# Moving weight splits, silus and normalisations within the queues of an mLSTM mixer

## The chip, the cores and the metric

One core of a Trainium2 chip runs the whole kernel. The time is the device time of one execution in microseconds (us); lower is better. The engines are TensorE (PE; its weight loads are PEld), VectorE (DVE), ScalarE (ACT), GpSimd (POOL) and SyncE (SP, which issues the transfers). Each takes its own instructions strictly in order and waits on semaphores for the others.

## The reference

Four layers work on 256 tokens of width 1024: an attention mixer and an MLP, another attention mixer and an MLP, then an mLSTM mixer, then a sparse-attention mixer, and a final norm. The change is in the mLSTM mixer:

```python
x_in, z = jnp.split(h @ w_in, 2, axis=-1)            # 2048 channels each
conv = sum(x_pad[:, tap:tap + S] * conv_w[tap] for tap in range(4))
x_conv = silu(conv + conv_b)
q, k, v = headwise(x_conv, w_q), headwise(x_conv, w_k), headwise(x_in, w_v)   # blocks of 4
gates = concatenate([q, k, v]) @ w_if + b_if
hh = mlstm(q, k, v, input gate, forget gate)          # 4 heads of 512
hn = layer_norm(hh) * ln_w
return ((hn + skip * x_conv) * silu(z)) @ w_out
```

## The kernel before

**Weights.** All large weights stream from memory in chunks of 128 x 2048 float32 through a ring of four slots. SyncE loads a chunk into `raw`; ScalarE rounds it to `w_hi` (`round_for`, L171, instruction L158); VectorE subtracts to get the rest `w_lo` (`rest_for`, L176, instruction L162); TensorE uses both, three matmuls for each product (L192 to L194). `round_for(act, c)` and `rest_for(dve, c)` both work on chunk c + 3. A round waits until the chunk is loaded and until the chunk that had the slot has been used; a rest waits for its round; a load waits for the rest of the chunk that had its raw slot; a product waits for the rest.

```python
act.wait_ge(chunk_used, c - (RING - 1))     # in round_chunk
dve.wait_ge(hi_ready, c + 1)                # in rest_chunk
sp.wait_ge(lo_ready, c - (RING - 1))        # in load_chunk
```

**The mLSTM mixer** is the class `Mlstm`. One method for each engine writes that engine's order out by hand. Chunks c0 to c0+7 give the 16 tiles of x (two for each chunk, 128 channels x 256 tokens), c0+8 to c0+15 those of z, and eight more chunks (`o0`) form the output projection.

*x half, `for n in range(self.N_X)`.* TensorE computes the chunk (`in_whole`) and then `tiles(n - 2)` (L1583, L1591): for the two tiles made two turns earlier, the products for k into bank 4 and for v into banks 5 and 6. `tiles(n)` waits for `silu_c(n)`, for GpSimd's block matrices (`build`, L1526 to L1529, two sets of buffers), and, since bank 4 is single, for `keep_tiles(n - 1)`. Behind turns 4 and 6 and chunks 8 and 9 comes `score` (L1606). VectorE: `keep_x(n)` (L1859) copies the chunk's result from the bank with the norm's factor, and `taps(n)` (L1874) adds taps 1 to 3 of the convolution, six instructions. ScalarE: `tap0(n)` (L1741) waits for keep_x(n) and starts the convolution; `taps(n)` waits for it; `silu_c(n)` (L1747) waits for taps(n); `keep_tiles(n)` (L1751, L1755) copies k and v out of the banks; `round_for`.

*z half.* `keep_z` (VectorE, L1864) and `silu_z` (ScalarE, L1760) make the gate. The order of TensorE is: chunk 8 with `tiles(6)` between its halves, score(2), chunk 9 with tiles(7), score(3), chunk 10, sums of the forget gate, chunk 11 with `keys`, half of chunk 12, `turn(0)`, `turn(1)`, its other half, `values(0)`, `turn(2)`, `turn(3)`, half of 13, `values(1)`, the other half, half of 14, `turn_y(0, 0)` (L1660), `values(2)`, `turn_y(1, 0)`, the other half, `values(3)`, `turn_y(0, 1)`, `turn_y(1, 1)`, chunk 15, `turn_y(2, 0)`, `turn_y(3, 0)`, a wait for all of keep_z, and the output projection with `turn_y(2, 1)` and `turn_y(3, 1)` in its first chunk.

Around it: `keep(hd)` (ScalarE, L1770) copies the turned weights of a head, which `values(hd)` needs. `statistics(hd)` (VectorE, L1931 to L1937) takes mean and variance of a head's values; `root(q)` (ScalarE, L1779, a sqrt) waits for two heads of them; `normals(q)` (VectorE, L1943 to L1948: a reciprocal, nm, two y0) waits for the root, and `normal(hd)` (ScalarE, L1774: y1) for nm. `turn_y(hd, part)` waits for y0 and y1 of its head. `mix(hd, part)` (VectorE, L1955) adds the transposed y to `skip(hd)` (ScalarE, L1784); GpSimd multiplies by silu(z) (L1549); `high(hd, part)` (ScalarE, L1789) and `keep_low(hd, part)` (VectorE, L1961) split the product for the output projection, which waits for keep_low of its head.

ScalarE loads another function table (ACT_TABLE_LOAD) when it goes from sqrt to silu and back; a copy needs none.

The functions that the change touches, as they are before it:

Of the kernel before, what the change touches and what calls it, by code (L numbers as in the profile page):

```python
# [88 lines left out]
def build(nc, x, chunks, small_in, const_in, even_in, ml_in, nsa_in, fnorm_in, out):  # L89
# [64 lines left out]
    def round_chunk(act, c, lap, slot, first_lap=False):  # L154
        act.wait_ge(raw_loaded[slot], lap * 16 + 16)
        if not first_lap:
            act.wait_ge(chunk_used, c - (RING - 1))
        act.activation(w_hi[slot][:, :], raw[slot][:, :], ACT.Copy).then_inc(hi_ready, 1)  # L158

    def rest_chunk(dve, c, slot):  # L160
        dve.wait_ge(hi_ready, c + 1)
        dve.tensor_tensor(w_lo[slot][:, :], raw[slot][:, :], w_hi[slot][:, :].bitcast(F32),  # L162
                          ALU.subtract).then_inc(lo_ready, 1)
# [7 lines left out]
    def round_for(act, c):  # L171
        c += AHEAD
        if c < N_CHUNKS:
            round_chunk(act, c, c // RING, c % RING, c < RING)

    def rest_for(dve, c):  # L176
        c += AHEAD
        if c < N_CHUNKS:
            rest_chunk(dve, c, c % RING)
# [51 lines left out]
    class Norm:  # L231
# [11 lines left out]
        def act(self, act):  # L243
            act.wait_ge(self.sum_ready, 1)
            act.activation(self.ss[:, 1, :], self.ss[:, 0, :], ACT.Sqrt, scale=1.0 / D, bias=EPS)\
               .then_inc(self.std_ready, 1)
            for k in range(KT):
                if k % 2 == 0:
                    act.wait_ge(self.turned, k // 2 + 1)
                act.activation(self.h_hi[:, k, :], bank[4 + k // 2][:, (k % 2) * S:(k % 2) * S + S],  # L250
                               ACT.Copy, scale=self.gain[:, k:k + 1]).then_inc(self.hi_ready, 1)
# [1191 lines left out]
    class Mlstm:  # L1443
# [347 lines left out]
        def act(self, act):  # L1791
            c0, o0, f = self.c0, self.o0, self.forget
            self.inp.act(act, 1)
            self.before.stats.square(act, 1, self.before.added)
            self.stats.factor_act(act)
            round_for(act, c0)
            act.wait_ge(self.rows_done.sem, self.rows_done.at(1))
            act.activation(self.rows[:, :], bank[4][:, 0:S], ACT.Copy).then_inc(self.rows_kept.sem, 1)
            for n in range(self.N_X):
                self.tap0(act, n)  # L1800
                if n >= 1:
                    self.silu_c(act, n - 1)
                if n >= 2:
                    self.keep_tiles(act, n - 2)
                if n >= 1:
                    round_for(act, c0 + n)
            self.silu_c(act, 7)
            self.keep_tiles(act, 6)
            round_for(act, c0 + 8)
            self.silu_z(act, 0)  # L1810
            self.keep_tiles(act, 7)
            round_for(act, c0 + 9)
            f.act(act)
            round_for(act, c0 + 10)
            for hd in range(ML_HEADS):
                self.exp(act, hd)
            act.wait_ge(self.em_in.sem, self.em_in.at(1))
            act.activation(self.em[:, :, :], self.em[:, :, :], ACT.Exp, scale=2.0).then_inc(self.em_ready.sem, 1)
            round_for(act, c0 + 11)
            self.keep(act, 0)  # L1820
            self.keep(act, 1)
            self.skip(act, 0)
            round_for(act, c0 + 12)
            self.keep(act, 2)
            self.keep(act, 3)
            for n in range(1, 5):
                self.silu_z(act, n)
            round_for(act, c0 + 13)
            self.skip(act, 1)
            self.root(act, 0)  # L1830
            self.normal(act, 0)
            self.normal(act, 1)
            self.silu_z(act, 5)
            round_for(act, c0 + 14)
            self.skip(act, 2)
            self.high(act, 0, 0)
            self.high(act, 1, 0)
            self.skip(act, 3)
            self.silu_z(act, 6)
            round_for(act, c0 + 15)  # L1840
            self.root(act, 1)
            self.normal(act, 2)
            self.normal(act, 3)
            self.high(act, 0, 1)
            self.high(act, 1, 1)
            self.silu_z(act, 7)
            for hd, part in self.TURNS[4:]:
                self.high(act, hd, part)
            for n in range(N_G * ML_HEADS):
                round_for(act, o0 + n)  # L1850
            for g in range(N_G):
                self.out_stats.square(act, g, self.added)
# [111 lines left out]
        def dve(self, dve):  # L1964
            c0, o0, f = self.c0, self.o0, self.forget
            self.before.add(dve, 1)
            self.inp.dve(dve, 1)
            self.stats.mean(dve)
            self.stats.factor_dve(dve)
            dve.wait_ge(self.stats.step.sem, self.stats.step.at(3))  # L1970
            for t in range(TT):
                dve.tensor_scalar(self.diag[:, t, :], ident, self.stats.factor(t), None, ALU.mult).then_inc(self.diag_ready.sem, 1)
            rest_for(dve, c0)
            dve.wait_ge(self.rows_kept.sem, self.rows_kept.at(1))
            for n in range(self.N_X):
                self.keep_x(dve, n)
                if n >= 2:
                    rest_for(dve, c0 + n - 1)
                self.taps(dve, n)
            rest_for(dve, c0 + 7)  # L1980
            dve.wait_ge(self.wc_ready.sem, self.wc_ready.at(1))
            self.keep_z(dve, 0)
            rest_for(dve, c0 + 8)
            self.keep_z(dve, 1)
            rest_for(dve, c0 + 9)
            self.gates(dve)
            f.nlog_dve(dve)
            self.keep_z(dve, 2)
            dve.wait_ge(self.gate_step.sem, self.gate_step.at(7))
            f.sums_dve(dve, self.ig[:, :, :])  # L1990
            rest_for(dve, c0 + 10)
            for hd in range(ML_HEADS):
                self.lows(dve, hd)
            dve.wait_ge(self.low_ready.sem, self.low_ready.at(2 * ML_HEADS))
            dve.tensor_tensor(self.em[:, :, :], self.low[:, :, :], f.c[:, :, :].rearrange("p t h -> p h t"), ALU.subtract)\
                .then_inc(self.em_in.sem, 1)
            for hd in range(ML_HEADS):
                self.weigh(dve, hd)
            self.keep_z(dve, 3)
            self.dens(dve)  # L2000
            rest_for(dve, c0 + 11)
            self.keep_z(dve, 4)
            rest_for(dve, c0 + 12)
            self.statistics(dve, 0)
            self.statistics(dve, 1)
            rest_for(dve, c0 + 13)
            self.normals(dve, 0)
            self.keep_z(dve, 5)
            self.mix(dve, 0, 0)
            self.statistics(dve, 2)  # L2010
            self.mix(dve, 1, 0)
            self.keep_low(dve, 0, 0)
            self.keep_low(dve, 1, 0)
            rest_for(dve, c0 + 14)
            self.keep_z(dve, 6)
            self.statistics(dve, 3)
            self.mix(dve, 0, 1)
            self.mix(dve, 1, 1)
            self.normals(dve, 1)
            self.keep_low(dve, 0, 1)  # L2020
            self.keep_low(dve, 1, 1)
            rest_for(dve, c0 + 15)
            self.keep_z(dve, 7)
            for hd, part in self.TURNS[4:]:
                self.mix(dve, hd, part)
            for hd, part in self.TURNS[4:]:
                self.keep_low(dve, hd, part)
            for n in range(N_G * ML_HEADS):
                rest_for(dve, o0 + n)
                if n == N_G * ML_HEADS - 1:  # L2030
                    self.add(dve, 0)
            self.add(dve, 1)
# [621 lines left out]
    for b in range(2):  # L2654
        for g in range(GROUPS):
            n = b * GROUPS + g
# [8 lines left out]
    with stage() as tmp:  # L2665
# [18 lines left out]
        c0 = FIRST["nsa_cmp"]  # L2684
# [372 lines left out]
```

## Time and profile before

| | before |
|---|---|
| time, median of 3 runs (lowest to highest) | 1066.63 us (1066.33 to 1069.29) |
| time of the profiled execution | 1066.63 us |
| its span, first to last instruction | 1064.8 us |
| mean clock granted to TensorE | 0.986 of 2.4 GHz |
| mLSTM mixer in the span | about 617 to 805 us |
| from issue to landing of a 1024 KB chunk, median | 4.8 us |

The span is what the trace shows; 1.8 us lie around it. An engine's busy time says how full it is, not whether anything waits for it. In a timeline, instructions of one line that follow each other are merged: x6 is six instructions and the time that they took together. The brackets at the end of a row give the idle time ahead of it and who ended it. Instructions of one engine overlap by up to 0.1 us, so the distance from one start to the next is the better measure of cost.

### The profile page before, as it was taken

The page shows a single profiled execution, that of the slowest core. Times are in us where ns is not written, and L with a number is a line of the kernel's source. Part 1 is how long each engine was busy: PE and PEld are TensorE (multiplying, and loading weights), DVE is VectorE, ACT ScalarE, POOL GpSimd, SP SyncE. Part 2 cuts the span into 40 slices and gives each one's busy share as a digit, 9 for nine tenths or more (in the row PEclk, how much of TensorE's full clock was granted, in tenths as well). Part 3 has the DMA queues.
Part 4 walks back from the last instruction along what each step waited for, and adds up shares of the span by engine and source line. Part 5 has one row for each costly group of instructions (what it writes and reads, how often), then busy time and mean ns, then how long its engine had stood idle before and what let it go on. Part 6 is the DMA issues. An engine that isn't in the chain of part 4 may idle for free. (4 is left out here: it accounts for less than half of the span.)

```text
span 1064.8 us, 15094 instructions
## 1 busy us (share of the span) xinstructions
PE 1008.6 (95%) x5936; PEld 848.1 (80%) x5936; DVE 645.0 (61%) x1142; ACT 550.0 (52%) x928; POOL 123.2 (12%) x160
## 2 busy tenths in 40 slices
PE   5998999999999999999999999999898999969995
PEld 4866788888887776888888899998787999946675
DVE  4766687754456555677744557757855455367751
ACT  5586555543445776555534355558634245226651
POOL 0565000000000000000000705501301000300000
PEclk9999999999999999999999999999999999989998
DMA  9622465555535242465555533433263544000001
GB/s 339 240 79 80 158 203 193 191 191 180 189 124 204 107 158 78 138 209 175 193 198 195 198 117 119 154 124 119 80 235 138 181 150 145 2 1 2 1 1 60
DMA packets 21927, 150.38 MB, mean 141 GB/s; under 512 B 2528, under 2 KB 2656, under 8 KB 4448
## 3 DMA queue, kind: packets, MB, share of 16 engines
q1 hardware_dynamic: 21856, 149.41, 39.3%
q8 instruction: 47, 0.77, 0.3%
q14 instruction: 24, 0.20, 0.1%
HBM read 148.35 MB, written 1.05 MB: 140 GB/s over the span
## 5 line engine op out<-in xcount | busy, mean ns | idle before, releaser
L162 DVE TENSOR_TENSOR w_lo<-raw,w_hi 128x2048 fp32r<-128x2048 f32 x130 | 299.0, 2302 | 173.8 <-ACT w_hi L158 173.5
L158 ACT ACTIVATE w_hi<-raw 128x2048 fp32r<-128x2048 f32 x136 | 259.7, 1913 | 168.6 <-PE bank L194 168.6
L1166 PE MATMUL bank<-h,w_hi 128*128 128x512 f32 x512 | 181.1, 399 | 0.0
L1167 PE MATMUL bank<-h,w_lo 128*128 128x256 f32 x512 | 143.8, 281 | 0.0
L1166 PEld LDWEIGHTS bank<-h,w_hi 128*128 128x128 f32 x512 | 96.2, 188 | 24.1
L192 PE MATMUL bank<-w_hi,mlp_u_hi 128*128 128x512 f32 x256 | 101.4, 396 | 0.0
L193 PE MATMUL bank<-w_lo,mlp_u_hi 128*128 128x512 f32 x256 | 101.2, 396 | 0.0
L194 PE MATMUL bank<-w_hi,mlp_u_lo 128*128 128x512 f32 x256 | 101.2, 395 | 0.0
L1167 PEld LDWEIGHTS bank<-h,w_lo 128*128 128x128 f32 x512 | 96.7, 189 | 0.0
L192 PE MATMUL bank<-w_hi,h 128*128 128x512 f32 (+1 forms) x176 | 69.4, 394 | 6.6 <-DVE w_lo L2395 5.0
L192 PE MATMUL bank<-h,w_hi 128*128 128x256 f32 x256 | 74.8, 292 | 0.0
L193 PE MATMUL bank<-h,w_hi 128*128 128x256 f32 x256 | 72.4, 283 | 0.0
L194 PE MATMUL bank<-h,w_lo 128*128 128x256 f32 x256 | 72.3, 283 | 0.0
L193 PE MATMUL bank<-w_lo,h 128*128 128x512 f32 (+1 forms) x176 | 67.5, 384 | 0.0
L194 PE MATMUL bank<-w_hi,h 128*128 128x512 f32 (+1 forms) x176 | 67.5, 383 | 0.0
L1213 ACT ACTIVATE mlp_work<-bank 128x256 f32<-128x256 f32 x64 | 21.1, 381 | 78.1 <-PE bank L1167 78.1
L194 PEld LDWEIGHTS bank<-w_hi,mlp_u_lo 128*128 128x128 f32 x256 | 48.1, 188 | 11.6
L192 PEld LDWEIGHTS bank<-w_hi,mlp_u_hi 128*128 128x128 f32 x256 | 48.1, 188 | 11.5
L193 PEld LDWEIGHTS bank<-w_lo,mlp_u_hi 128*128 128x128 f32 x256 | 48.1, 188 | 11.4
L192 PE MATMUL bank<-h_hi_s,w_hi 128*128 128x256 f32 x192 | 55.1, 287 | 0.0
L193 PE MATMUL bank<-h_lo_s,w_hi 128*128 128x256 f32 x192 | 54.3, 283 | 0.0
L194 PE MATMUL bank<-h_hi_s,w_lo 128*128 128x256 f32 x192 | 54.3, 283 | 0.0
(400 smaller groups left out, 2059.0 us busy)
## 6 DMA issues: line engine op xcount, KB each, us to landing
raw<-in_chunks SPq DMA_DIRECT2D x136, 1024.0 KB, 4.8
xres<-in_x SPq DMA_DIRECT2D x2, 512.0 KB, 5.8
raw<-in_chunks SPq DMA_DIRECT2D x2, 512.0 KB, 7.9
out<-final_xn SPq DMA_DIRECT2D x2, 512.0 KB, 2.7
ml_z<-in_ml SPq DMA_DIRECT2D x1, 896.0 KB, 6.0
small<-in_small SPq DMA_DIRECT2D x1, 583.0 KB, 13.5
even_const<-in_even SPq DMA_DIRECT2D x1, 576.0 KB, 15.4
final_gain<-in_fnorm SPq DMA_DIRECT2D x1, 512.0 KB, 4.7
```

Of the source, the lines that this page charges most:

```text
L158: act.activation(w_hi[slot][:, :], raw[slot][:, :], ACT.Copy).then_inc(hi_ready, 1)
L162: dve.tensor_tensor(w_lo[slot][:, :], raw[slot][:, :], w_hi[slot][:, :].bitcast(F32), ALU.subtract).then_inc(lo_ready, 1)
L192: pe.matmul(dst, a_hi, b_hi, start=start, stop=False)
L193: pe.matmul(dst, a_hi, b_lo, start=False, stop=False)
L194: return pe.matmul(dst, a_lo, b_hi, start=False, stop=stop)
L1166: pe.matmul(dst[:, :], w_hi[slot][:, cols], h[:, k, :, :], start=(k == 0), stop=False)
L1167: last = pe.matmul(dst[:, 0:S], w_lo[slot][:, cols], h[:, k, 0, :], start=False, stop=(k == KT - 1))
L1213: act.activation(self.low[half], self.up_bank(n, half)[:, S:2 * S], ACT.Copy).then_inc(self.low_ready.sem, 1)
```

## The change

No instruction is added or removed; orders change on two engines. In the x half ScalarE does `silu_c(n - 1)` ahead of `tap0(n)`, and VectorE's rest in turn n is that of `c0 + n` instead of `c0 + n - 1`. In the z half ScalarE's `round_for(c0 + 12)` moves behind keep 2 and 3 and three silus, `silu_z(4)` and `skip(1)` come ahead of `round_for(c0 + 13)`, and `high(0, 1)`, `high(1, 1)` come ahead of `root(1)`. VectorE does `rest_for(c0 + 13)` between the statistics of heads 0 and 1, `keep_z(5)` ahead of `normals(0)`, and the first two `keep_low(.., 1)` ahead of `normals(1)`.

```diff
@@ Mlstm.act
             for n in range(self.N_X):
-                self.tap0(act, n)
                 if n >= 1:
                     self.silu_c(act, n - 1)
+                self.tap0(act, n)
                 if n >= 2:
                     self.keep_tiles(act, n - 2)
                 if n >= 1:
@@
             self.skip(act, 0)
-            round_for(act, c0 + 12)
             self.keep(act, 2)
             self.keep(act, 3)
-            for n in range(1, 5):
+            for n in range(1, 4):
                 self.silu_z(act, n)
+            round_for(act, c0 + 12)
+            self.silu_z(act, 4)
+            self.skip(act, 1)
             round_for(act, c0 + 13)
-            self.skip(act, 1)
             self.root(act, 0)
             self.normal(act, 0)
             self.normal(act, 1)
@@
             round_for(act, c0 + 15)
+            self.high(act, 0, 1)
+            self.high(act, 1, 1)
             self.root(act, 1)
             self.normal(act, 2)
             self.normal(act, 3)
-            self.high(act, 0, 1)
-            self.high(act, 1, 1)
             self.silu_z(act, 7)
@@ Mlstm.dve
             for n in range(self.N_X):
                 self.keep_x(dve, n)
-                if n >= 2:
-                    rest_for(dve, c0 + n - 1)
+                if n >= 1:
+                    rest_for(dve, c0 + n)
                 self.taps(dve, n)
-            rest_for(dve, c0 + 7)
             dve.wait_ge(self.wc_ready.sem, self.wc_ready.at(1))
@@
             rest_for(dve, c0 + 12)
             self.statistics(dve, 0)
+            rest_for(dve, c0 + 13)
             self.statistics(dve, 1)
-            rest_for(dve, c0 + 13)
+            self.keep_z(dve, 5)
             self.normals(dve, 0)
-            self.keep_z(dve, 5)
             self.mix(dve, 0, 0)
@@
             self.mix(dve, 1, 1)
-            self.normals(dve, 1)
             self.keep_low(dve, 0, 1)
             self.keep_low(dve, 1, 1)
+            self.normals(dve, 1)
             rest_for(dve, c0 + 15)
```

## Rows read from the trace of the kernel before

**Rows 1.** The page, busy time of each engine (share of the span), instructions.
```profile
PE 1008.6 (95%) x5936; PEld 848.1 (80%) x5936; DVE 645.0 (61%) x1142; ACT 550.0 (52%) x928; POOL 123.2 (12%) x160
```
**Rows 2.** Waits of PE, 610 to 800: us in total, times, longest.
```profile
PE bank L192 <- DVE ml_z L1864: 3.9, 1, 3.9
PE bank L1583 <- ACT ml_c L1747: 0.7, 1, 0.7
```
**Rows 3.** Timeline of PE, x half: start us, us, instruction, tiles, count.
```profile
652.04 1.02 PE L1583 MATMUL bank<-ml_c,ml_bdm 128*128 128x256 f32 x4
...
669.82 1.02 PE L1583 MATMUL bank<-ml_c,ml_bdm 128*128 128x256 f32 x4
...
685.00 1.10 PE L1583 MATMUL bank<-ml_c,ml_bdm 128*128 128x256 f32 x4
```
**Rows 4.** Timeline of DVE, turn 1 and turn 4 of the x loop.
```profile
632.95 0.69 DVE L1859 TENSOR_TENSOR ml_x<-bank,ml_rows 128x512 f32<-128x512 f32 x1
634.22 2.46 DVE L1874 SCALAR_TENSOR_TENSOR ml_c<-ml_x,small,ml_c 128x255 f32<-128x255 f32 x6 [0.58 <-ACT ml_c L1741]
...
652.24 0.69 DVE L1859 TENSOR_TENSOR ml_x<-bank,ml_rows 128x512 f32<-128x512 f32 x1 [1.68 <-PE bank L194]
652.85 2.28 DVE L162 TENSOR_TENSOR w_lo<-raw,w_hi 128x2048 fp32r<-128x2048 f32 x1
655.05 3.05 DVE L1874 SCALAR_TENSOR_TENSOR ml_c<-ml_x,small,ml_c 128x255 f32<-128x255 f32 x6
```
**Rows 5.** Timeline of ACT, the same turn 4.
```profile
652.97 0.91 ACT L1741 ACTIVATE ml_c<-ml_x,small 128x256 f32<-128x256 f32 x2 [2.99 <-DVE ml_x L1859]
653.78 0.89 ACT L1747 ACTIVATE ml_c<-ml_c,small 128x256 f32<-128x256 f32 x2
654.58 0.57 ACT L1751 ACTIVATE ml_k<-bank 128x512 f32<-128x512 f32 x1
...
655.61 1.91 ACT L158 ACTIVATE w_hi<-raw 128x2048 fp32r<-128x2048 f32 x1
```
**Rows 6.** Timeline of POOL, the first block operation of turn 4, beside a rest.
```profile
653.68 1.71 POOL L1526 TENSOR_TENSOR ml_bdm<-ml_blk_m,const 128x128 f32<-128x128 f32 x1 [3.39 <-PE bank L1591]
```
**Rows 7.** Windows: length, busy time (count) by engine, clock, DMA share, GB/s.
```profile
20.00:22.00 2.00, 0.54 (x2) 0.48 (x3) 2.00 (x2) 2.00 (x6) 0.00 (x0) 1.00 1.01 413
21.40:26.00 4.60, 4.54 (x20) 3.81 (x21) 2.83 (x6) 4.00 (x9) 0.00 (x0) 1.00 1.04 376
89.97:94.00 4.03, 4.03 (x18) 2.96 (x18) 0.00 (x0) 0.81 (x1) 3.79 (x4) 0.58 0.00 0
758.40:763.00 4.60, 4.60 (x14) 3.59 (x15) 1.51 (x4) 2.27 (x5) 2.81 (x4) 0.63 0.68 228
87.60:89.90 2.30, 0.04 (x1) 0.00 (x0) 2.30 (x5) 1.38 (x1) 2.13 (x3) 1.00 0.00 0
```
**Rows 8.** Timeline of ACT, z half.
```profile
720.86 1.70 ACT L1784 ACTIVATE ml_c<-ml_c,small 128x256 f32<-128x256 f32 x4
...
727.10 1.28 ACT L1760 ACT_TABLE_LOAD   x1
728.39 2.19 ACT L1760 ACTIVATE ml_z<-ml_z 128x512 f32<-128x512 f32 x4
```
**Rows 9.** Timeline of DVE, statistics of head 0 and y0 of two heads.
```profile
726.61 1.29 DVE L1931 BATCH_NORM_STATS2 ml_bn<-bank 128x6 f32<-128x512 f32 x2
...
735.83 1.52 DVE L1948 TENSOR_SCALAR ml_x<-bank,ml_mv,ml_rs 128x512 f32<-128x512 f32 x2
```
**Rows 10.** Timeline of PE, the first turn_y.
```profile
737.52 0.60 PE L1660 MATMUL bank<-const,ml_x 128*128 128x128 f32 x4
```
**Rows 11.** Timelines of DVE and POOL, the tail of the z half.
```profile
749.50 1.66 DVE L1955 SCALAR_TENSOR_TENSOR ml_c<-bank,small,ml_c 128x256 f32<-128x256 f32 x4
...
757.66 0.68 DVE L1864 TENSOR_TENSOR ml_z<-bank,ml_rows 128x512 f32<-128x512 f32 x1
...
750.13 2.84 POOL L1549 TENSOR_TENSOR ml_z<-ml_c,ml_z 128x256 f32<-128x256 f32 x4 [6.02 <-DVE ml_c L1955]
```

## Prediction

> **What bounds the kernel now.** I read the page first: TensorE is busy 95% of the span [rows 1], and the kernel runs for 1064.8 us inside a time of 1066.63 us. So what counts is not who is busy but where TensorE waits, and whether the new order makes it wait. The view of waits, taken for the mLSTM stage alone, is next: in 190 us TensorE waits twice, 0.7 us for a silu near its start and 3.9 us for z tile 7 at its end [rows 2]. That is all that an edit of orders can give back there, with what the clock loses after the second. The rest of the stage runs at TensorE's own pace. Then come the timelines of the four engines: they give the length of a turn of the x loop and of each step in it, and, in the second half, how far each step is ahead of TensorE.
>
> A turn of TensorE is one chunk, one tiles and in every second turn a score; two turns take 17.78 us (tiles at 652.04 and at 669.82), 8.89 each on average [rows 3]. VectorE and ScalarE run beside it with slack, because VectorE splits the chunk that ScalarE rounded a turn earlier: in a turn its rest starts straight after keep_x, and the taps follow [rows 4].
>
> **The x loop.** The edit of VectorE's loop changes which chunk is split. Before, turn n splits the chunk that ScalarE rounded in turn n-1. After, it splits the one that ScalarE rounds in the same turn, at the end of that turn's queue, and the taps of turn n stand behind it. ScalarE's round stands behind tap0(n), which waits for keep_x(n). That closes a ring through both engines: keep_x(n), tap0(n), keep_tiles(n-2), round, rest, taps(n), keep_x(n+1). No buffer gives it slack.
>
> Its length, step by step: keep_x to tap0 0.73 us (652.24 to 652.97), the two tap0 0.81 (to 653.78), keep_tiles 1.03 (654.58 to 655.61), the round 1.91 and 0.04 of handing over [rows 4, 5], the rest 2.20 (652.85 to 655.05), the taps. The six taps took 2.46 us, 0.09 of it overlapping what follows, in turn 1, and 3.05 in a turn in which GpSimd builds its blocks at the same time [rows 4]. So the ring takes 9.1 us at the least and 9.75 at the most, against TensorE's 8.89: even the lower bound is too long. silu_c(n-1) costs nothing in it: in front of tap0(n) it runs during keep_x(n); without that cover it would add 0.8 a turn.
>
> Which end? GpSimd's blocks start when TensorE has done the v products, about when the round ends. A rest that meets them holds them up: the first block operation took 1.71 us beside a rest [rows 6], and what is held falls on the taps. In the turns without a score that is nearly the whole of them, in the others half. I take 9.57, nearer the upper row. The Trainium skill (SBUF — State Buffer, section "SBUF: two separate sides") says that a VectorE operation with two SBUF inputs and a GpSimd operation that reads SBUF lock each other out for a whole instruction. The row of the held block agrees; by the rule alone the taps too would be stopped and not stretched, and the ring would sit at its upper end.
>
> Turn 1 has no keep_tiles: keep_x(1) stays at 632.95, round and rest follow, and keep_x(2) is at 632.95 + 0.73 + 0.81 + 1.95 + 2.20 + 2.85 = 641.5, where it was 636.6 (taps between the two lengths). Five turns of 9.57 put keep_x(7) at 689.3. TensorE feels this through bank 4: tiles(6) waits for keep_tiles(5), which is in ScalarE's turn 7 and ends 0.73 + 0.81 + 0.57 + 0.04 = 2.15 us after keep_x(7) begins: 691.5. It began at 685.00 [rows 3]. **Loop: +6.5 us** (9.1 a turn gives +3.6, 9.75 gives +7.4). On the way, tiles(2) waits until 653.2 where it would be reached at 651.3 (652.04 less the first wait), and tiles(4) until 672.4; those stalls of 1 to 2 us are inside the 6.5, as is the first wait of 0.7, which the earlier silu_c(0) does remove. The silu table load, 1.28 us, moves into ScalarE's wait for tap results. The moved rests also free raw slots: loads start later than before by up to 7 us, yet are used two turns later, so they cost nothing.
>
> The last stall before 691.5 is about 4.4 us. After the gap of 3.86 us at 754.5 TensorE was granted 0.63 of 2.4 GHz over 4.6 us, that is three quarters of the stretch at the 1.2 GHz level and 1.7 us lost; after one of 2.3 us at 87.6 it was 0.58 over 4.0 us; after the first wait of the kernel's start, 1.5 us between 20 and 22, it stayed at 1.00 [rows 7]. **Clock after the loop: +1.6** (0 if the stall were under 2 us).
>
> From chunk 9 on TensorE sets the pace again, keep_z(0) and round(c0+8) being done a little before they are needed: the shift stays 8.1.
>
> **The z part.** Times here are those of before, without the shift. ScalarE's round(c0+12) moves from straight behind skip(0) [rows 8] to behind keep(2), keep(3) and three silus. keep(3) ends when the table load starts, 727.10; the load, then three silus of 0.53 end at 729.98; the round ends at 731.9 (it was 724.4). TensorE does not need that chunk for long. But on VectorE rest(c0+12) stands in front of statistics(0), which began at 726.61 [rows 9]. VectorE now waits 8 us and does rest(c0+12) to 734.1, statistics(0) to 735.8 (1.7), rest(c0+13) (its round, behind silu_z(4) 0.53 and skip(1) 1.60, ends at 735.8) to 738.1, statistics(1) to 739.8, keep_z(5) to 740.4. root(0) waits for both statistics; reciprocal and nm take 0.35, so normals' y0 begin at 740.75 where they began at 735.83 [rows 9]. Each y0 or y1 takes about 0.8, so turn_y(0,0) can start at 741.7; it started at 737.52 [rows 10]. **+4.2 us** on TensorE, and the stall is long enough for the clock again: **+1.6**. The bounds: 3.7 to 4.7, since all lies on one chain of measured steps. What hid keep, silu and round before was that VectorE had its rest done by 726.7.
>
> **The tail.** VectorE's order is the same from here to the mixes, so mix(0,1) moves from 749.50 by 5.8 to 755.3. Then high(0,1) and high(1,1) come ahead of root(1), and keep_low ahead of normals(1). GpSimd begins 0.63 after the mix and takes 2.84 for its four [rows 11]: 758.8. The last high adds 0.4: 759.2. Only then the sqrt table, 1.28 like the silu table, the root 0.2 and the two small VectorE steps 0.35: 761.05. y0 1.45, rest(c0+15) 2.20, keep_z(7) 0.7: 765.4. It ended at 758.34 [rows 11]: 7.05 later, of which 5.8 is the shift. **Tail: +1.2** (0 to 2.5). Before, the highs filled the time between the root and the rest; now four GpSimd operations stand between the mixes and the root. TensorE's clock after this wait is lost as before (plus or minus 1.6). The Trainium skill (ScalarE: Activation LUTs, section "What ACT_TABLE_LOAD costs") counts about 2.66 us for a change of tables, drain included. Here a silu starts 1.29 us after its load began [rows 8]; by the page's price the tail would be 1.4 longer, an estimate from it.
>
> **Sum.** 6.5 + 1.6 + 4.2 + 1.6 + 1.2 = 15.1 us, on the profiled execution's 1066.63, which is also the median: 1081.7.
>
> **Rivals.**
> - The z part is hidden and the loop alone costs: TensorE has values(2) and half a chunk behind turn_y(0,0), but its queue is in order, which speaks against. 1066.6 + 8.1 = 1074.7 (the tail's 1.2 apart).
> - The loop is hidden and the z part alone costs, 4.2 + 1.6 + 1.2: 1073.6. It would need a ring under 8.89 us, and the smallest rows give 9.1.
> - Both waits come, the clock does not fall: 15.1 - 3.3 gives 1078.4. The two gaps above 2 us in [rows 7] speak against it.
> - Faster: keep_low ahead of normals(1) lets TensorE's last wait of 3.9 us [rows 2] close, because z tile 7 no longer queues behind them. That is worth at most 3.9 + 1.7 of clock and the first 0.7, so 1060.3. It decides only if GpSimd's four products, which the root now follows, took less time than the 1.28 us of the table load behind them; they take 2.84 [rows 11], and the loop's ring would have to be free too.
> - The change does nothing: the splits are only moved within slack, 1066.6. It needs the ring and the z chain both inside TensorE's pace.
>
> **How the numbers follow.** Both waits with clock: 0.70; loop alone 0.09; z part alone 0.07; both without clock 0.08; faster 0.04; nothing 0.02. A difference under 0.3% (3.2 us) can't be told from none. The forecast's own range is 6.5 to 7.4 and 3.6 for the loop, with the other bounds: 1077 to 1086. To leave out no more than 2 in 10 it goes down to the loop alone: 1074 to 1086.5. Slower 0.94, same 0.02, faster 0.04.
>
> **What would show it.** Right: keep_x from turn 2 to 7 spaced 9.1 to 9.75 us, "tiles" waiting for keep_tiles on ScalarE three times, the longest about 4 us at 687; VectorE idle for 8 us before a rest at the start of the statistics; TensorE waiting about 4 us at turn_y(0,0) for y0 or y1; the clock at the lower level after both; keep_z(7) about 15 us later than before. Wrong: keep_x spaced by TensorE's 7.54 and 10.24; VectorE's statistics in place at chunk 13; GpSimd's builds stretching a rest much beyond 2.3 us; a second half-clock stretch in the tail.

## The result and the profile after

| | before | after |
|---|---|---|
| median (lowest to highest) | 1066.48 us (1063.93 to 1069.29) | 1083.39 us (1080.83 to 1084.57) |
| ratio, 95% interval | | 1.0154 (1.0122 to 1.0186) |
| profiled execution: span, mean clock | 1064.8 us, 0.986 | 1080.0 us, 0.980 |

Slower by 16.9 us in the medians, 15.2 in the two spans. The code ahead of the mLSTM stage is the same in both, yet keep_x(0) begins at 629.32 us before and at 628.74 after; all shifts below are taken from that instruction on, so that 0.6 us of it does not count.

The waits of TensorE over the stage, us in total, times, longest. They stand against [rows 2]:

```profile
PE bank L1660 <- ACT ml_x L1774: 7.4, 2, 4.0
PE bank L1583 <- ACT ml_k L1751: 7.4, 4, 4.1
PE bank L192 <- DVE ml_z L1865: 1.4, 1, 1.4
```

The 0.7 us for the silu is gone, and of the 3.9 us for z tile 7 a wait of 1.4 is left; in their place are four waits for ScalarE's keep_tiles (0.2, 1.8, 1.3 and 4.1 us, at tiles(1), (2), (4) and (6)) and two for its y1 (4.0 us at turn_y(0,0), 3.5 at turn_y(2,0)). Line numbers of VectorE's methods are one higher than before.

**The loop.** VectorE's timeline (start, duration, instruction, idle time before it), the stretch from keep_x(1) to keep_x(3), then from keep_x(6) on; against [rows 4]:

```profile
632.38 0.69 DVE L1860 TENSOR_TENSOR ml_x<-bank,ml_rows 128x512 f32<-128x512 f32 x1
635.84 2.29 DVE L162 TENSOR_TENSOR w_lo<-raw,w_hi 128x2048 fp32r<-128x2048 f32 x1 [2.78 <-ACT w_hi L158]
638.05 3.05 DVE L1875 SCALAR_TENSOR_TENSOR ml_c<-ml_x,small,ml_c 128x255 f32<-128x255 f32 x6
641.03 0.68 DVE L1860 TENSOR_TENSOR ml_x<-bank,ml_rows 128x512 f32<-128x512 f32 x1
645.53 2.50 DVE L162 TENSOR_TENSOR w_lo<-raw,w_hi 128x2048 fp32r<-128x2048 f32 x1 [3.83 <-ACT w_hi L158]
647.96 2.75 DVE L1875 SCALAR_TENSOR_TENSOR ml_c<-ml_x,small,ml_c 128x255 f32<-128x255 f32 x6
650.64 0.68 DVE L1860 TENSOR_TENSOR ml_x<-bank,ml_rows 128x512 f32<-128x512 f32 x1
...
679.51 0.68 DVE L1860 TENSOR_TENSOR ml_x<-bank,ml_rows 128x512 f32<-128x512 f32 x1
684.02 2.29 DVE L162 TENSOR_TENSOR w_lo<-raw,w_hi 128x2048 fp32r<-128x2048 f32 x1 [3.83 <-ACT w_hi L158]
686.23 3.04 DVE L1875 SCALAR_TENSOR_TENSOR ml_c<-ml_x,small,ml_c 128x255 f32<-128x255 f32 x6
689.20 0.68 DVE L1860 TENSOR_TENSOR ml_x<-bank,ml_rows 128x512 f32<-128x512 f32 x1
```

From turn 2 on the same hole of 3.83 us stands before every rest (2.78 in turn 1, which has no keep_tiles): VectorE waits for the round of its own turn. keep_x no longer has an idle time in front of it: VectorE, which waited there for TensorE before, no longer does. From 641.03 to 689.20 are five turns of 9.63 us. On TensorE the longest wait stands at tiles(6), against [rows 3]:

```profile
691.44 1.05 PE L1583 MATMUL bank<-ml_c,ml_bdm 128*128 128x256 f32 x3 [4.14 <-ACT ml_k L1751]
```

It began 55.68 us after keep_x(0) before and begins 62.70 after it now: +7.0. Windows of this wait, of the 0.6 us and the 5 us behind it, then of the wait of the z half and the 4.8 us behind that (length, busy time and count by engine, granted clock, share and GB/s of transfers), against [rows 7]:

```profile
687.40:691.40 4.00, 0.00 (x0) 0.00 (x0) 2.48 (x5) 2.50 (x6) 1.60 (x4) 1.00 0.60 246
691.40:692.00 0.60, 0.56 (x3) 0.54 (x4) 0.00 (x0) 0.60 (x3) 0.00 (x0) 1.00 0.00 0
691.40:696.40 5.00, 4.96 (x25) 4.75 (x26) 2.70 (x2) 2.27 (x3) 2.42 (x2) 0.66 0.00 0
```
```profile
745.80:749.70 3.90, 0.00 (x0) 0.00 (x0) 3.76 (x11) 1.09 (x3) 0.00 (x0) 1.00 0.77 279
749.70:754.50 4.80, 4.76 (x11) 2.34 (x12) 2.09 (x4) 4.77 (x6) 1.41 (x2) 0.64 0.13 50
```

Both times the clock is 1.00 through the wait and about two thirds in the 5 us after it. By the starts of instructions this cost 1.65 us the first time (tiles(6) is 7.02 late, score(3), where the clock is whole again, 8.67) and 1.7 the second (from turn_y(0,0) to turn_y(0,1) 10.60 us, 8.90 before).

**The z half.** VectorE, from keep_z(4) to the two y0, against [rows 9]:

```profile
731.40 0.69 DVE L1865 TENSOR_TENSOR ml_z<-bank,ml_rows 128x512 f32<-128x512 f32 x1 [2.36 <-PE bank L194]
739.99 2.29 DVE L162 TENSOR_TENSOR w_lo<-raw,w_hi 128x2048 fp32r<-128x2048 f32 x1 [7.90 <-ACT w_hi L158]
742.20 1.29 DVE L1932 BATCH_NORM_STATS2 ml_bn<-bank 128x6 f32<-128x512 f32 x2
...
743.92 2.29 DVE L162 TENSOR_TENSOR w_lo<-raw,w_hi 128x2048 fp32r<-128x2048 f32 x1
746.13 1.29 DVE L1932 BATCH_NORM_STATS2 ml_bn<-bank 128x6 f32<-128x512 f32 x2
...
748.70 1.52 DVE L1949 TENSOR_SCALAR ml_x<-bank,ml_mv,ml_rs 128x512 f32<-128x512 f32 x2
```

The hole of 7.90 us is the predicted one: VectorE stands before rest(c0+12) from 732.1 to 740.0, while the values of head 0, which it should take statistics of, are ready from 733.9 on. TensorE's view, the first turn_y, against [rows 10]:

```profile
749.74 0.80 PE L1660 MATMUL bank<-const,ml_x 128*128 128x128 f32 x4 [3.96 <-ACT ml_x L1774]
```

**The tail.** ScalarE, the last high, the sqrt table and the root; in front, GpSimd's four products, against [rows 11]:

```profile
764.07 3.20 POOL L1549 TENSOR_TENSOR ml_z<-ml_c,ml_z 128x256 f32<-128x256 f32 x4 [6.02 <-DVE ml_c L1956]
```
```profile
767.30 0.42 ACT L1789 ACTIVATE ml_y_hi<-ml_z 128x256 fp32r<-128x256 f32 x1 [0.47 <-POOL ml_z L1549]
767.73 1.28 ACT L1779 ACT_TABLE_LOAD   x1
769.03 0.20 ACT L1779 ACTIVATE ml_std<-ml_var 128x4 f32<-128x4 f32 x1
```

keep_z(7) begins at 773.20 (757.66 before). Behind the later root, y1 of heads 2 and 3 comes later too, and TensorE waits for it at turn_y(2,0), where it had no wait before:

```profile
770.60 1.73 PE L1660 MATMUL bank<-const,ml_x 128*128 128x128 f32 x7 [3.46 <-ACT ml_x L1774]
```

Then come the 1.4 us for z tile 7: 3.46 + 1.40 us in this tail, where before had one wait of 3.85. The projection's first matmul begins 145.20 us after keep_x(0), 129.08 before.

### The profile page after: what moved, and what is told of

The parts are those of the page before. It is cut to its first block and busy times, and to the rows that moved or that the text cites. A ratio compares the mean times of both kernels' runs of the same rounds, so it can differ in the third digit from the quotient of the medians.

```text
span 1080.0 us, 15094 instructions
## 1 busy us (share of the span) xinstructions
PE 1014.0 (94%) x5936; PEld 852.8 (79%) x5936; DVE 646.5 (60%) x1142; ACT 551.4 (51%) x928; POOL 125.7 (12%) x160
## 5 line engine op out<-in xcount | busy, mean ns | idle before, releaser
L192 PEld LDWEIGHTS bank<-w_hi,mlp_u_hi 128*128 128x128 f32 x256 | 48.1, 188 | 11.5
## 6 DMA issues: line engine op xcount, KB each, us to landing
even_const<-in_even SPq DMA_DIRECT2D x1, 576.0 KB, 15.2
```

The source lines that it names most:

```text
L192: pe.matmul(dst, a_hi, b_hi, start=start, stop=False)
```

## The experiments

The table reads each profile at the same marks, in us after that run's own keep_x(0): tiles(6), the first matmul of the output projection, and turn_y(2,1) inside the projection's first chunk, at which the clock is whole again (in e4 some 0.3 us later). The difference in that mark is set beside the difference of the medians (each against the runs of before on the same chip).

| kernel | tiles(6) | projection | turn_y(2,1) | difference | medians | ratio (95%) |
|---|---|---|---|---|---|---|
| before | 55.68 | 129.08 | 133.53 | | | |
| after | 62.70 | 145.20 | 149.64 | +16.1 | +16.9 | 1.0154 (1.0122 to 1.0186) |
| e1 loop only | 62.73 | 138.93 | 144.01 | +10.5 | +10.5 | 1.0095 (1.0077 to 1.0113) |
| e2 z half only | 55.69 | 136.53 | 141.17 | +7.6 | +7.7 | 1.0070 (1.0051 to 1.0090) |
| e4 silu only | 54.68 | 128.09 | 133.37 | -0.2 | -0.2 | 1.0004 (0.9986 to 1.0023) |
| e10 loop, silu left | 69.85 | 144.88 | 149.31 | +15.8 | +16.1 | 1.0138 (1.0114 to 1.0162) |
| e5 rest behind taps | 54.42 | 135.18 | 139.93 | +6.4 | +6.9 | 1.0058 (1.0035 to 1.0080) |
| e6 round back | 62.76 | 143.07 | 147.85 | +14.3 | +12.6 | 1.0107 (1.0087 to 1.0127) |
| e3 tail only | 55.69 | 130.70 | 134.86 | +1.3 | +2.7 | 1.0019 (1.0004 to 1.0033) |
| e9 short tail | 54.42 | 124.50 | 127.36 | -6.2 | -6.7 | 0.9933 (0.9913 to 0.9953) |

**e1, the loop alone.** Before, with these edits:

```diff
 act: silu_c(n - 1) ahead of tap0(n)
 dve: keep_x(n)
-     if n >= 2: rest_for(c0 + n - 1)
+     if n >= 1: rest_for(c0 + n)
      taps(n)
```

> The x half as changed (silu ahead of tap0, the rest of the same turn ahead of the taps), the z half as before. Theory (ring of both engines, 9.6 us a turn): tiles(6) starts 6.5 to 7.1 us later, about 1.65 us of clock behind its wait of about 4 us, and nothing is given back: 1066.5 + 8.4 = 1074.9, with keep_x 9.6 us apart. Rival (the loop is hidden, all is lost in the z half): 1066 to 1067, keep_x 7.5 and 10.2 apart.

1075.91 us. keep_x lies 9.5 to 9.7 us apart from turn 2 on, and tiles(6) is 7.05 late: the ring is there without any edit of the z half, and nothing of it is given back. The rival is out. But the sum is 10.5 and not 8.4. The 2 us are in the clock. This run's tiles(6) and the window behind it:

```profile
690.92 2.04 PE L1583 MATMUL bank<-ml_c,ml_bdm 128*128 128x256 f32 x4 [4.00 <-ACT ml_k L1751]
```
```profile
690.90:695.90 5.00, 4.98 (x19) 4.64 (x20) 2.72 (x2) 2.25 (x3) 1.88 (x2) 0.50 0.00 0
```

With a wait as long as after's (4.00 against 4.14), the clock is already at its 1.2 GHz level when TensorE resumes, and stays there for all 5 us: 2.8 us lost up to score(3) against 1.65 in after. It fell inside the wait, whose last 0.9 us read:

```profile
690.00:690.90 0.90, 0.00 (x0) 0.01 (x1) 0.00 (x0) 0.90 (x3) 0.00 (x0) 0.51 0.01 0
```

The last wait of the stage costs 0.6 more than before in the same way.

**e2, the z half alone.** Before, with the edits of the z half and the tail.

> The z half as changed, the x half as before. Theory: turn_y(0,0) 4.1 us late, 1.65 of clock behind it, the tail 1.6: 1066.5 + 7.4 = 1073.9; with the loop alone this adds up to the whole change. Rival (z half hidden by TensorE's own work): 1066 to 1068. Rival (the two parts are not independent): the sum of the two differences is over 2 us off 16.

1073.09 us; 7.45 us to the projection, 7.6 behind it. Its waits for y1 are 7.4 us in total, 4.0 the longest, those of after. So the rival of hidden work is out. The two medians add up to 18.2, which meets the condition of the expectation's last rival (over 2 us off 16). But the waits are independent: tiles(6) is 7.05 late with the loop alone and 7.02 in after, and the z half's waits are those of after. What does not add up is the clock, which cost e1 1.8 us more than after.

**e4, the silu alone.** Before, with `silu_c(act, n - 1)` ahead of `tap0(act, n)` and nothing else.

> Before, with only silu_c(n-1) ahead of tap0(n) on ScalarE. Theory: harmless and slightly good, TensorE's first wait of 0.7 us goes (0.9 from start to start), 1065.6; nothing else moves. Rival (putting the silu first delays tap0 and so the ring): slower by up to 0.8 a turn, 1068 or more.

1065.19 us, no difference that can be told. The rival is out: from turn 3 on keep_x stays 7.5 and 10.2 us apart, as before. tiles(6) and the projection are each 1.0 earlier, as the theory has it, but turn_y(2,1) only 0.2, and the matmul behind it, at which the clock is whole again, 0.0. Its window after the last wait, whose length is that of before (3.85), reads 0.50 where [rows 7] has 0.63:

```profile
756.40:761.00 4.60, 4.59 (x11) 3.62 (x12) 1.52 (x4) 2.28 (x5) 2.80 (x4) 0.50 0.66 228
```

In this profile a gain of 1.0 us ahead of a wait was lost in the clock behind it. That the earlier wait is the reason is not shown; executions of one kernel differ by as much (below).

**e10, the ring with the silu in it.** e1 without ScalarE's edit: tap0(n), silu_c(n-1), keep_tiles(n-2), round.

> The x half with VectorE's edit alone; ScalarE keeps tap0(n) ahead of silu_c(n-1), so that silu_c stands inside the ring. Theory: a ring of 9.6 + 0.8 = 10.4 us a turn, tiles(6) 7.0 + 4.0 + about 0.7 = 11.5 us late, clock 1.65 to 2.8: 1079. Rival (what sets the turn is not this ring but TensorE or GpSimd): no change against the loop with both edits, 1075.9.

1082.15 us. keep_x(2) and keep_x(7):

```profile
646.37 0.68 DVE L1859 TENSOR_TENSOR ml_x<-bank,ml_rows 128x512 f32<-128x512 f32 x1
...
698.60 0.68 DVE L1859 TENSOR_TENSOR ml_x<-bank,ml_rows 128x512 f32<-128x512 f32 x1
```

They lie 52.23 us apart, 10.45 a turn, against 9.63: one more item of 0.8 on one engine's queue lengthens every turn by 0.8, which is what a closed ring does. The rival is out. My figure for tiles(6) was too low (11.5 against 14.2), because the first turn takes the silu and its table load as well (10.94 against 8.65) and the last has one more silu ahead of keep_tiles(5). So VectorE's edit of the loop, by itself, costs nearly as much as the whole change.

**e5, the rest behind the taps.** The whole change, with this in the loop:

```diff
-     if n >= 1: rest_for(c0 + n)
      taps(n)
+     if n >= 1: rest_for(c0 + n)
```

> The whole change, but in the x half VectorE does the taps first and then the rest of the same turn's chunk. Theory (it is the taps behind the rest that make the ring too long): the ring is 0.73 + 0.81 + 1.03 + 1.95 + 2.20 = 6.7 us, inside TensorE's 7.5, so the loop costs nothing and the silu's 0.9 is gained: 1083.4 - 7.0 - 1.65 - 0.9 = 1073.8, TensorE waits for no keep_tiles. Rival (a rest that waits for the same turn's round is too late in itself): stays near 1083, at least above 1079.

1072.29 us. VectorE still waits for the round of its own turn, but does the taps meanwhile:

```profile
636.21 0.68 DVE L1860 TENSOR_TENSOR ml_x<-bank,ml_rows 128x512 f32<-128x512 f32 x1
...
642.93 0.68 DVE L1860 TENSOR_TENSOR ml_x<-bank,ml_rows 128x512 f32<-128x512 f32 x1
...
647.45 2.29 DVE L162 TENSOR_TENSOR w_lo<-raw,w_hi 128x2048 fp32r<-128x2048 f32 x1 [0.55 <-ACT w_hi L158]
649.65 0.68 DVE L1860 TENSOR_TENSOR ml_x<-bank,ml_rows 128x512 f32<-128x512 f32 x1
...
658.89 0.69 DVE L1860 TENSOR_TENSOR ml_x<-bank,ml_rows 128x512 f32<-128x512 f32 x1 [2.43 <-PE bank L194]
```

Turns 2 and 3 take 6.72 us each, the 6.7 of the expectation, with 0.55 us left of the hole before the rest, and then keep_x waits for TensorE again. No wait for keep_tiles is left, and tiles(6) is 1.3 earlier than before. So the early rest costs nothing by itself; what costs is that the taps stand behind it.

**e6, the round back.** The whole change, with ScalarE's `round_for(act, c0 + 12)` back behind `skip(0)`.

> The whole change, with ScalarE's round(c0+12) back behind skip(0). Theory: VectorE's wait of 8 us ahead of statistics(0) goes, but rest(c0+13), which still stands between the statistics, waits for its round behind skip(1) until 734.0 in the frame of before, so statistics(1) ends at 737.9 and turn_y(0,0) starts at 739.9: its stall falls from 4.1 to about 2.3, 1.8 us less in all, 1081.6, clock loss as before. Rival (the round alone made the stall): it vanishes with its clock, 1077.6.

1078.71 us, 12.6 above its before where after stands 16.9 above: 4.3 less, where 1.8 was expected. The hole moved as foreseen, from in front of rest(c0+12) to in front of rest(c0+13):

```profile
733.40 2.29 DVE L162 TENSOR_TENSOR w_lo<-raw,w_hi 128x2048 fp32r<-128x2048 f32 x1 [0.40 <-ACT w_hi L158]
...
743.02 2.29 DVE L162 TENSOR_TENSOR w_lo<-raw,w_hi 128x2048 fp32r<-128x2048 f32 x1 [5.64 <-ACT w_hi L158]
```

and the stall at the first turn_y is 2.15 us, near the 2.3. What was not foreseen is that no clock is lost behind it; the wait and the 5 us after it:

```profile
746.70:748.80 2.10, 0.00 (x0) 0.00 (x0) 1.96 (x7) 1.09 (x3) 0.00 (x0) 1.00 0.87 335
748.80:753.80 5.00, 4.96 (x27) 3.51 (x28) 3.69 (x10) 4.97 (x6) 1.42 (x2) 1.00 0.14 56
```

This profile lost 2.8 at tiles(6), like e1, and its mark says +14.3 where the medians say +12.6. It is also the longest of the five executions, 1079.77 us at a mean clock of 0.979; the other four took 1076.75 to 1078.82 at 0.982 or 0.983. The rival (the round alone) is out in its wait, which is halved and not gone; the 1077.6 that it gave is closer to the time than the theory's 1081.6, for the clock's sake.

**e3, the tail alone.** Before, with `high(0, 1)` and `high(1, 1)` ahead of `root(1)`, and the two `keep_low` ahead of `normals(1)`.

> Before, with only the tail's two swaps: high(0,1), high(1,1) ahead of root(1), keep_low of the same ahead of normals(1). Theory: the root, its table and the normalisation follow GpSimd's four products; from keep_x(0) to the first matmul of the output projection 129.1 us before, 130.5 to 130.8 now, 1067.0 in time. Rival (keep_low out of normals' way lets z tile 7 come earlier): that distance falls below 128.5.

The projection starts 130.70 us after keep_x(0), 1.6 later than before, within the theory's figures, and the new wait at turn_y(2,0) is that of after:

```profile
756.40 1.94 PE L1660 MATMUL bank<-const,ml_x 128*128 128x128 f32 x8 [3.46 <-ACT ml_x L1774]
```

The time, 1068.79, is 2.7 above before, its interval just above none. The rival is out.

**e9, a version that beats both.** Before, with the loop of e5 and this tail:

```diff
      normals(1)
+     keep_z(7)
      keep_low(0, 1); keep_low(1, 1)
-     rest_for(c0 + 15)
-     keep_z(7)
      mix(2, 0); mix(3, 0)
+     rest_for(c0 + 15)
      mix(2, 1); mix(3, 1)
```

> A version meant to be better than both: before, with silu ahead of tap0, VectorE's taps ahead of the rest of the same turn, and at the end keep_z(7) straight after normals(1), then the two keep_low, mix(2,0), mix(3,0), and only then rest(c0+15). Theory: TensorE's last wait ends at 755.4 instead of 758.4 in the frame of before, is 0.8 to 1 us long, and the clock stays at full speed: 3.0 + 1.65 + 1.35 for the x half gives 6 us less, 1059.5; from keep_x(0) to the first projection matmul 124.7 instead of 129.1. Rival (another wait takes its place, for keep_low or a late rest): over 1063.

1059.41 us, 0.9933 of before. Of the 6.2 us at the last mark, 1.3 come from the loop (tiles(6)), 3.3 from the shorter wait ahead of the projection and 1.6 from the clock. That wait is 0.6 us, for keep_low, and the clock is whole behind it:

```profile
752.86 0.47 PE L192 MATMUL bank<-w_hi,ml_y_hi 128*128 128x512 f32 x1 [0.59 <-DVE ml_y_lo L1961]
```
```profile
752.90:757.50 4.60, 4.60 (x24) 3.86 (x25) 4.60 (x8) 2.57 (x4) 3.58 (x3) 1.00 0.00 0
```

## Why the prediction held, point by point

The time lies in the range and 1.7 us above the forecast. The ring, the z chain and the longer tail are the mechanisms that were forecast; the account of the clock held in its sum and not as a rule. The terms, each between the marks named above, and what the trace of after gave (16.1 us in all; the medians lie 0.8 further apart, which these marks do not explain):

- **The ring**, 9.57 us a turn: 9.63. Shown by e10 (one item more, 0.81 a turn more) and e5 (the taps out of it, 6.72 and no cost). **Loop +6.5: +7.0.** The half microsecond is spread thinly: 0.06 in each of the five turns, and 0.1 each in turn 1 (8.65 against 8.55) and on the way from keep_x(7) to tiles(6) (2.24 against 2.15). I had GpSimd's blocks stretch the taps only. In three of the five turns a rest that met a running GpSimd operation took 2.50 us and not 2.29, a sign that the forecast listed as one of being wrong, though not much beyond 2.3. It did not lengthen the ring: the taps behind it took 2.75 and not 3.05, and rest and taps together 5.10, against 5.18 in the two other turns.
- **The rule of the port.** The Trainium skill (SBUF — State Buffer, section "SBUF: two separate sides") has VectorE with two SBUF inputs and a GpSimd operation that reads SBUF lock each other out for whole instructions. The rests agree, on both sides now: a block operation, 0.40 us by itself, took 2.45 beside a rest, and a rest begun at 645.53, with a GpSimd operation running until 645.90, took 2.50. The taps, at 3.05 against 2.46 for six, are slowed beside GpSimd's small operations and not stopped for all of them.
- **The waits of the loop** came at tiles(2), (4) and (6) as forecast, and a fourth, of 0.2, at tiles(1). **The first wait** of before went, as said; e4 shows that by itself it was worth 1.0 us at the projection.
- **z half +4.2: +4.1** (turn_y(0,0) 121.00 us after keep_x(0) against 108.20, less 8.67 by which score(3) is late). Both links of the chain cost: e6 undoes one and half of the stall stays.
- **Tail +1.2: +1.6**, mis-sized. GpSimd's four products, taken at 2.84 as before, took 3.20, as they did in e3. keep_low, which also reads two SBUF tensors, now runs between them instead of behind; that this is the reason is likely, but no run takes it out. e3 gave the same 1.6 alone. The forecast did not have the wait of 3.46 us at turn_y(2,0). It left the sum alone, since keep_z(7) still ends last, as forecast.
- **Clock +1.6 twice: 1.65 and 1.7** in after. The last wait cost what it did before: 4.44 us from the projection's start to turn_y(2,1), 4.45 before. The clock was down for longer, though: already at 0.50 from turn_y(2,0) on, whose matmuls and those of turn_y(3,0) took 1.94 us instead of 1.29, hidden in the wait for z tile 7. The sum came right, in part by luck: the step was wrong as a rule. I treated the loss as a price fixed by the length of the wait, lost above 2 us. Waits of 4.00 to 4.14 us cost 1.65 in after and 2.8 in e1; the last wait, 3.85 in before and in e4, cost 1.0 more in e4; and one of 2.15 in e6 cost nothing, where the 2.3 us at 87.6 in before, in another stage, did [rows 7]. With e1's loss after would have been 1.1 us longer.
- **The rivals.** Loop or z half hidden: out by e2 and e1. Both without clock: out by the windows of after. Faster: the tail's swaps do not bring z tile 7 forward (e3); placing keep_z(7) ahead of the rest does (e9).

What was said of loads (later by up to 7 us, yet free) held: in after no wait for a load appears in the stage on any engine.

What stays open: why the same wait costs the clock 1.65 in one execution and 2.8 in another, with the same code ahead. One profile was taken of each kernel; of the other executions there is the time and the mean clock over the whole kernel, which does not say in which stage it was lost. They do differ within one kernel: of the 17 runs of before beside e6, the ten up to 1066.23 us had a mean clock of 0.985 or more, the seven from 1066.26 to 1070.23 us one of 0.982 or 0.983. In e1, though, two runs at 0.979 and four at 0.982 lie within 0.9 us of each other. The difference between +14.3 and +12.6 of e6, and between +1.3 and +2.7 of e3, would fit such a spread but is not shown to be it.

## What to carry to other kernels

Before moving a producer's consumer one turn earlier, follow the turn round both queues: when the item waited for is produced at the end of the same turn, the two in-order queues close into a ring, and its length, added up from the starts of its steps, has to be under the bottleneck engine's turn. What stands behind such a wait but does not need it (here the taps, and later the statistics) belongs in front of it. And look at what stands between the bottleneck's last wait and its releaser: here the rest of a chunk that the projection takes only as its third.

## What the runs showed of the hardware

- The clock's loss behind a wait depends on more than the wait: nothing behind 2.15 us (e6), 1.6 to 1.7 us behind 3.85 to 4.14 us (before, after), 2.6 to 2.8 us behind 3.85 to 4.02 us (e4, e1, e6). In e1 the granted clock was at its lower level 0.9 us before TensorE resumed (0.51), in after it was still 1.00 in the first 0.6 us behind the wait. The Trainium skill (TensorE: Matmul & The Clock Gate, section "What's actually happening") says that the count of slow matmuls varies between runs of one kernel; the 17 runs of before, in two groups by mean clock, point the same way. So a difference of 1 us between two single executions, as in e4's profile, can be the clock's and not the edit's.
- The code ahead of the stage is the same in all ten profiles, yet keep_x(0) begins anywhere from 626.72 (e5) to 631.79 us (e10). Comparing within the stage from a mark of its own took that out and left the differences of the medians to within 0.8 us in seven of the nine kernels.
